# Sixteen gate columns moved out of a padded projection group, and VectorE's low halves of four groups spread between other work

## The edit

The 16 gate columns of group 5 are added on the chip, by one GpSimd instruction, into the zero columns 48 to 63 of the first query head (block 6, after both blocks have landed), and the second half of group 5 (the gate columns and zeros) is no longer multiplied: `quarters(5)` is 2. From group 6 to group 14 the quarters sit two buffers further on. The gate product `gk_up` reads 64 rows, 48 of them against zero weights, waits for the evacuation of group 6 and is issued before the third quarter of group 7 (`HALF + 2`) rather than between groups 6 and 7. On VectorE the low halves of groups 6 to 9, which were done four in a row, are placed one by one between the other work.

```diff
+HALF, GKD, GKD_ROW = 5, 16, 48
+        def quarters(i):
+            return range(2 if i == HALF else 4)
+        def quarters_before(i):
+            return 4 * i - (2 if i > HALF else 0)
+        def place(i, m):
+            return (m + 2) % 4 if HALF < i < N_IN else m
...
@@ SyncE, loads of the weight blocks
+                    if n == HALF + 2:
+                        sp.wait_ge(gkd_moved, 1)
                     sp.wait_ge(*freed(N_IN if n == Q_LOAD else n - 2))
...
@@ TensorE, split_products
-                for m in range(4):
+                for m in quarters(i):
+                    if i == HALF + 2 and m == 2:
+                        gk_up()
...
@@ TensorE, gk_up
-                pe.wait_ge(mixed, 6)
+                pe.wait_ge(proj_out, 7)
-                    mm = pe.matmul(PS[:, 5, b * 256:(b + 1) * 256], SM[0:16, W_GK + b * P:W_GK + (b + 1) * P], FM[0:16, 11, :],
+                    mm = pe.matmul(PS[:, 5, b * 256:(b + 1) * 256], SM[0:64, W_GK + b * P:W_GK + (b + 1) * P], FM[0:64, 11, :],
...
@@ TensorE, order
                 group(6)
-                gk_up()
                 kk_spread()
                 group(7)
...
@@ ScalarE
-                act.wait_ge(w_done, 4 * i - 3 + m)
-                act.copy(EH[:, m, :], whole_block(SPLIT[i])[:, m * 512:(m + 1) * 512]).then_inc(w_hi, 1)
+                act.wait_ge(w_done, quarters_before(i) - (0 if i == N_IN else 3 - m))
+                act.copy(EH[:, place(i, m), :], whole_block(SPLIT[i])[:, m * 512:(m + 1) * 512]).then_inc(w_hi, 1)
...
                 elif g == 6:
+                    act.copy(FM[0:64, 11, :], ps[0:64, 0, :])
...
@@ VectorE, order
                 kk_max()
+                for m in range(3):
+                    w_low(6, m)
                 keys_scaled()
-                w_lows(6)
+                w_low(6, 3)
+                w_low(7, 0)
                 kk_turned()
+                w_low(7, 1)
                 mix(5)
+                w_low(7, 2)
                 bonus()
-                w_lows(7)
+                w_low(7, 3)
+                kk_units()
                 gla_biases()
-                kk_units()
-                rows_of_a()
-                w_lows(8)
+                w_low(8, 0)
+                w_low(8, 1)
+                dve.wait_ge(exp_ready, 1)
+                for c in range(2):
+                    rows_of_a(c)
+                w_low(8, 2)
+                rows_of_a(2)
+                w_low(8, 3)
+                w_low(9, 0)
                 gla_gates()
+                w_low(9, 1)
                 columns_of_b()
-                w_lows(9)
+                w_low(9, 2)
+                columns_decayed(BT)
+                w_low(9, 3)
+                columns_decayed(KT)
+                link(dve.tensor_tensor(STAT[:, 28:31], STAT[:, 28:31], E1[:, :, 0, 128], ALU.mult))
+                dve.sem_inc(ab_ready, 1)
                 w_lows(10)
...
@@ GpSimd
+                pool.wait_ge(*loaded(HALF))
+                pool.wait_ge(*loaded(HALF + 1))
+                pads = RING[:, 0, 0:1024].rearrange("p (d n) -> p d n", d=DC)[:, :, GKD_ROW:64]
+                gkd = RING[:, 1, 1024:2048].rearrange("p (d n) -> p d n", d=DC)[:, :, 0:GKD]
+                pool.tensor_tensor(pads, pads, gkd, ALU.add).then_inc(gkd_moved, 1)
```

More of the change, by code:

```diff
@@ L79 @@
 NC = sum(CAND_ROWS)
-XC_PIECES, SM_PIECES, ROW_PIECES = 7, 2, 3
+XC_PIECES, SM_PIECES, ROW_PIECES = 7, 4, 3
+HALF, GKD, GKD_ROW = 5, 16, 48
 N_PIECES = XC_PIECES + SM_PIECES + ROW_PIECES
@@ L286, in trunk @@
         w_hi, w_lo, w_done = sem("w_hi"), sem("w_lo"), sem("w_done")
+        gkd_moved, kkn_read = sem("gkd_moved"), sem("kkn_read")
         q_out, sc_done, sc_out = sem("q_out"), sem("sc_done"), sem("sc_out")
@@ L302, in trunk @@
         ring_landed = [ring0_landed, ring1_landed]
+        def quarters(i):
[4 more added lines that the diff above has]
+            return (m + 2) % 4 if HALF < i < N_IN else m
         def lows_made(i, m):
-            return w_lo, 4 * i + m + 1
+            return w_lo, quarters_before(i) + m + 1
         def freed(n):
             if n in SPLIT:
-                return lows_made(SPLIT.index(n), 3)
+                return w_lo, quarters_before(SPLIT.index(n) + 1)
             return res_done, n - N_IN + 1
@@ L324, in group_done @@
         def group_done(n):
-            return w_done, 4 * SPLIT.index(n) + 4
+            return w_done, quarters_before(SPLIT.index(n) + 1)
         def u_lows_made(m, j, few):
@@ L355, in param_piece @@
                 if i < SM_PIECES:
-                    w = N_SMALL // SM_PIECES
-                    s = slice(w * i, w * (i + 1))
-                    dma = sp.dma_start(SM[:, s], small[l, :, s])
+                    to, rows_of, s = ((slice(0, P), slice(0, P), slice(0, 384)), (slice(0, P), slice(0, P), slice(384, W_GK)),
+                                      (slice(0, GKD_ROW), slice(GKD, 64), slice(W_GK, N_SMALL)), (slice(GKD_ROW, 64), slice(0, GKD), slice(W_GK, N_SMALL)))[i]
+                    dma = sp.dma_start(SM[to, s], small[l, rows_of, s])
                 elif i < SM_PIECES + XC_PIECES:
@@ L475, in split_products @@
             def split_products(i, bank, k=None):
-                for m in range(4):
+                for m in quarters(i):
+                    if i == HALF + 2 and m == 2:
+                        gk_up()
                     pe.wait_ge(*lows_made(i, m))
-                    w_hi_m = EH[:, m, :].rearrange("p (c n) -> p c n", c=4)
-                    w_lo_m = EL[:, m, :].rearrange("p (c n) -> p c n", c=4)
+                    w_hi_m = EH[:, place(i, m), :].rearrange("p (c n) -> p c n", c=4)
+                    w_lo_m = EL[:, place(i, m), :].rearrange("p (c n) -> p c n", c=4)
                     o = PS[:, bank, m // 2 * 256:(m // 2 + 1) * 256]
@@ L496, in split_rows @@
                         pe.wait_ge(*lows_made(i, m))
-                        w_hi_m = EH[:, m, :].rearrange("p (c n) -> p c n", c=2)
-                        w_lo_m = EL[:, m, :].rearrange("p (c n) -> p c n", c=2)
+                        w_hi_m = EH[:, place(i, m), :].rearrange("p (c n) -> p c n", c=2)
+                        w_lo_m = EL[:, place(i, m), :].rearrange("p (c n) -> p c n", c=2)
                         for c in range(2):
@@ L1094, in w_high @@
             def w_high(i, m):
-                act.wait_ge(w_done, 4 * i - 3 + m)
-                act.copy(EH[:, m, :], whole_block(SPLIT[i])[:, m * 512:(m + 1) * 512]).then_inc(w_hi, 1)
+                act.wait_ge(w_done, quarters_before(i) - (0 if i == N_IN else 3 - m))
+                act.copy(EH[:, place(i, m), :], whole_block(SPLIT[i])[:, m * 512:(m + 1) * 512]).then_inc(w_hi, 1)
             def w_split(i):
                 landed(i)
-                for m in range(4):
+                if i == HALF + 1:
+                    act.wait_ge(gkd_moved, 1)
+                for m in quarters(i):
                     w_high(i, m)
@@ L1119, in evac_group @@
                         act.wait_ge(mixed, g - 1)
-                    ins = act.copy(RAW[:, g % 2, :, 1:257], ps)
+                    n = 1 if g == HALF else 2
+                    ins = act.copy(RAW[:, g % 2, 0:n, 1:257], ps[:, 0:n, :])
                 elif g == 6:
+                    act.copy(FM[0:64, 11, :], ps[0:64, 0, :])
                     ins = act.mul(GQK[:, 0:2, :], ps, float(GDK) ** -0.5)
@@ L1134, in u_split @@
                 if first and m < 4:
-                    act.wait_ge(w_done, 4 * len(SPLIT) - 3 + m)
+                    act.wait_ge(w_done, quarters_before(len(SPLIT)) - 3 + m)
                 else:
@@ L1302, in _ @@
                 evac_group(8)
-                act.wait_ge(ab_ready, 1)
+                act.wait_ge(kkn_read, 1)
                 for i in range(NT):
@@ L1526, in w_low @@
             def w_low(i, m):
-                dve.wait_ge(w_hi, 4 * i + m + 1)
-                dve.tensor_tensor(EL[:, m, :], whole_block(SPLIT[i])[:, m * 512:(m + 1) * 512], EH[:, m, :].bitcast(F32), ALU.subtract).then_inc(w_lo, 1)
+                dve.wait_ge(w_hi, quarters_before(i) + m + 1)
+                dve.tensor_tensor(EL[:, place(i, m), :], whole_block(SPLIT[i])[:, m * 512:(m + 1) * 512], EH[:, place(i, m), :].bitcast(F32), ALU.subtract).then_inc(w_lo, 1)
             def w_lows(i):
-                for m in range(4):
+                for m in quarters(i):
                     w_low(i, m)
@@ L1539, in mix @@
                 r = RAW[:, g % 2, :, :]
-                link(dve.tensor_tensor(TMP[:, 0:2, :], r[:, :, 0:256], r[:, :, 1:257], ALU.subtract))
-                for b in range(2):
+                blocks = 1 if g == HALF else 2
+                link(dve.tensor_tensor(TMP[:, 0:blocks, :], r[:, 0:blocks, 0:256], r[:, 0:blocks, 1:257], ALU.subtract))
+                for b in range(blocks):
                     n = 2 * g + b
[L1543 to L1547, removed]
```

(13 more changed lines are left out.)

## The computation

```python
for l in range(2):
    h = rms_norm(x, norm_mix[l])              # x: 256 x 1024
    z = h @ w_in[l]                           # columns split per head group
    z_ret, z_rwkv, z_gla = split(z)
    o = concat([retention(z_ret), rwkv7(z_rwkv, ...), gla(z_gla, gla_gk_up[l], ...)])
    x = x + o @ w_out[l]
    x = x + peer_ffn(rms_norm(x, norm_ffn[l]), ...)
# in gla: q and k are 4 heads of 48 columns, gk_d is 16 columns
# gk = log_sigmoid(gk_d @ gk_up + gk_bias) / 16
```

## Where the time went without the edit

| | |
|---|---|
| time, median of 3 | 2025.55 us |
| profiled execution, its own time | 2026.53 us |
| its span in the trace | 2024.7 us |
| TensorE (PE) busy | 2000.3 us, 99% |
| VectorE (DVE) busy | 1425.9 us, 70% |
| ScalarE (ACT) busy | 1343.6 us, 66% |
| GpSimd (POOL) busy | 402.8 us, 20% |
| chain that ended last | PE 95%, DVE 2%, ACT 2%, DMA 1% |

### One profiled run, no edit

The page is one execution under the profiler, slowest core; times in us unless marked ns, Lnnn a source line. Parts: engine busy times, 40 slices in busy tenths (PEclk is TensorE's granted clock), DMA queues, the critical chain, the costliest instruction groups (busy, mean ns, idle before and its releaser), DMA issues.

```text
span 2024.7 us, 47242 instructions
## 1 busy us (share of the span) xinstructions
PE 2000.3 (99%) x15700; PEld 1833.0 (91%) x15700; DVE 1425.9 (70%) x3078; ACT 1343.6 (66%) x3166; POOL 402.8 (20%) x358
## 2 busy tenths in 40 slices
PE   8999999999999999999999999999999999999998
PEld 8997999999999888888899979999999998888886
DVE  6864589688887666666678554987888876666666
ACT  6742566999999555555576335679999985555554
POOL 0333066322222000000004310763222210000000
PEclk9999999999999999999999999999999999999999
DMA  6422445444444556555543124554444445555554
GB/s 232 141 85 77 165 155 184 162 163 158 164 166 159 190 206 229 197 194 187 195 158 126 65 84 167 174 181 165 166 158 156 163 166 190 198 192 188 195 197 156
DMA packets 49622, 336.76 MB, mean 166 GB/s; under 512 B 5760, under 2 KB 8448, under 8 KB 9600
## 3 DMA queue, kind: packets, MB, share of 16 engines
q1 hardware_dynamic: 49536, 335.62, 48.4%
HBM read 334.54 MB, written 1.05 MB: 166 GB/s over the span
## 4 chain that ended last, share of the span: by engine, by line
PE 95%; DVE 2%; ACT 2%; DMA 1%; issue 0%; ACTq 0%; DVEq 0%
PE ps L916 12%; PE ps L917 12%; PE ps L918 12%; PE ps L947 11%; PE ps L948 11%; PE ps L946 11%; PE ps L486 3%; PE ps L487 3%; PE ps L488 3%; PE ps L926 1%; PE ps L927 1%; PE ps L843 1%; PE ps L502 1%; PE ps L504 1%; PE ps L503 1%; PE ps L619 1%
## 5 line engine op out<-in xcount | busy, mean ns | idle before, releaser
L916 PE MATMUL ps<-h_t_hi,expert_hi 128*128 128x256 f32 x2048 | 590.7, 288 | 0.3
L917 PE MATMUL ps<-h_t_lo,expert_hi 128*128 128x256 f32 x2048 | 578.5, 282 | 0.0
L918 PE MATMUL ps<-h_t_hi,expert_lo 128*128 128x256 f32 x2048 | 578.3, 282 | 0.0
L2133 POOL TENSOR_TENSOR expert_lo<-w_ring,expert_hi 128x512 fp32r<-128x512 f32 x204 | 285.9, 1410 | 684.4 <-ACT expert_hi L1138 683.7
L916 PEld LDWEIGHTS ps<-h_t_hi,expert_hi 128*128 128x128 f32 x2048 | 391.7, 191 | 1.2 <-ACT ps L1149 0.6
L946 PE MATMUL ps<-expert_hi,act_hi 128*128 128x512 f32 x1008 | 392.1, 389 | 0.0
L947 PE MATMUL ps<-expert_lo,act_hi 128*128 128x512 f32 x1008 | 392.1, 389 | 0.0
L948 PE MATMUL ps<-expert_hi,act_lo 128*128 128x512 f32 x1008 | 392.1, 389 | 0.0
L917 PEld LDWEIGHTS ps<-h_t_lo,expert_hi 128*128 128x128 f32 x2048 | 392.0, 191 | 0.0
L918 PEld LDWEIGHTS ps<-h_t_hi,expert_lo 128*128 128x128 f32 x2048 | 391.6, 191 | 0.0
L1138 ACT CAST expert_hi<-w_ring 128x512 fp32r<-128x512 f32 x512 | 307.7, 614 | 85.7 <-PE ps L918 67.7
(11 more groups left out here) (330 smaller groups left out, 3149.8 us busy)
## 6 DMA issues: line engine op xcount, KB each, us to landing
w_ring<-u_t SPq DMA_DIRECT2D x128, 1024.0 KB, 4.9
w_ring<-v_t SPq DMA_DIRECT2D x128, 1024.0 KB, 4.9
w_ring<-w_in SPq DMA_DIRECT2D x30, 1024.0 KB, 5.0
w_ring<-w_q SPq DMA_DIRECT2D x16, 1024.0 KB, 5.0
w_ring<-w_out SPq DMA_DIRECT2D x6, 1024.0 KB, 4.9
big<-xconst SPq DMA_DIRECT2D x14, 238.0 KB, 7.3
big<-w_out SPq DMA_DIRECT2D x2, 1024.0 KB, 4.9
big<-keys SPq DMA_DIRECT2D x2, 1024.0 KB, 6.2
```

Source lines behind the costliest of these rows:

```text
L916: pe.matmul(o, w_hi[:, c, :], HTH[:, d, :], start=d == 0, stop=False)
L917: pe.matmul(o, w_hi[:, c, :], HTL[:, d, :], start=False, stop=False)
L918: mm = pe.matmul(o, w_lo[:, c, :], HTH[:, d, :], start=False, stop=d == DC - 1)
L2133: pool.tensor_tensor(EL[:, m % 4, :], RING[:, m // 4, (m % 4) * 512:(m % 4 + 1) * 512], EH[:, m % 4, :].bitcast(F32), ALU.subtract).then_i ...
```

## Forecast, written ahead of the run

TensorE was taken to bound the kernel where the change acts. Per layer -2.9 + 2.0 + 2.4 + 1.5 = +3.0 us, twice +6.0, gave 2031.5 us, range 2021 to 2036.

## Measured

Slower: a run takes 0.59% more time than it did.

The changed kernel takes 2038.04 us (median of 4 runs, 2037.01 to 2038.55) against 2025.82 us before: slower by 12.2 us, ratio 1.0059, interval 1.0046 to 1.0072. The forecast was slower by 6 us, 2031.5 with a range up to 2036; the side was right and the time lies outside the range. The profiled execution took 2038.39 us. Single executions differ by the length of stretches in which TensorE's clock is at half; the medians are used throughout.

What follows compares the result with a forecast made beforehand.

Steps and rivals of the forecast that it cites:

- The halved group saves 2.9 us: Group 5 on TensorE: keeping two quarters of four removes half of 5.84 us, so 2.9 us per layer.
- The key norms come late, 2.0 us: After group 5: VectorE makes low half (7, 0) before turning the key norms, leaving TensorE 2.0 us idle.
- Group 8 loses 2.4 us: Group 8: later gate chain delays roundings; VectorE does rows of A between low halves, TensorE 2.4 us idle.
- Group 9 loses 1.5 us: Group 9: gates (2.3 us) and 0.93 us products stand between low halves, costing TensorE about 1.5 us more.
- Nothing further down: Behind group 9: the forecast's sum per layer had no term for any later stage.
- The other side that the forecast named: Norms and low halves come before TensorE needs them, nothing stalls: 2019.7 us; chance of faster 0.15.

## Looking back

### Why the change made the kernel slower, and where the forecast fell short

The main cause is the order of VectorE's low halves in groups 8 and 9 (a low half is one of the four `expert_lo` subtractions of a group, without which TensorE cannot multiply that quarter). With those alone put back to four in a row behind the other work, and everything else of the change kept, the kernel took 2029.7 us instead of 2038.0: 8.3 of the 12.2 us lost. With group 9 alone put back it took 2033.9 us. The changed kernel was 2038.04 us against 2025.82 before (ratio 1.0059, interval 1.0046 to 1.0072).

How it works: in the trace VectorE's instructions follow the order of the program, so one that waits holds all behind it. In the changed kernel VectorE comes to group 8's first low half with the rows of A (`rows_of_a`) still undone, and stands there 3.87 us, since ScalarE rounds group 8 only behind the gate's absolute value, exponential and logarithm. The rows that used to fill that time now come between group 8's low halves, and TensorE waits 1.06 and 0.44 us for them. In group 9 the gates and the products with the decays stand between the low halves, and TensorE waits 0.92, 1.33 and 0.49 us.

The forecast said: the halved group saves 2.9 us per layer, waits at the key norms, group 8 and group 9 cost 2.0, 2.4 and 1.5, in sum +3.0 and twice +6. The step that failed is the term for group 9: it was put at 1.5 us per layer and measured 3.9. Point by point, with what the first layer's trace shows:

- **The halved group saves 2.9 us.** Right as a change of TensorE's work: group 5 took 3.15 us from its first product to group 6's (46.72 to 49.87) instead of 6.00, so 2.85 less. The gain is on the path in the new order: with the whole group multiplied again the kernel took 2047.1 us, 9.1 more than the changed one. That is more than twice 2.9; in that run the clock was also at half in group 7 and for twice as long in group 9.
- **The key norms come late, 2.0 us.** Right: the first low half of group 7, now ahead of the norms, holds VectorE for 2.57 us behind the root and the decays, and TensorE starts the norms at 57.48, 7.61 us behind the start of group 6, whose products need 5.84: 1.8 us.
- **Group 8 loses 2.4 us.** Right in place and size: 7.84 us instead of 5.84, and 0.2 more ahead of it.
- **Group 9 loses 1.5 us.** This is the term that was mis-sized: 11.22 us from the end of group 8 to the level behind group 9, where it had been 7.30, so 3.9. VectorE's first and last low half of the group started 6.86 us apart (75.22 to 82.08); the forecast's own pieces, three low halves of 0.63, gates of 2.3 and two products of 0.93, make 6.05, so 0.8 us was missed there. A little over half of it is the products: they took 1.37 and 0.95 us, and in the kernel before the three products of this kind had taken 0.93, 1.25 and 1.36, so 0.93 was the shortest of three. Why a product takes 0.93 us in one place and 1.37 in another stays open. And behind the waits TensorE's clock was granted at 0.50 from 82 to about 85.3 us, with products 0.21 us apart instead of 0.12, which cost 1.1 us; the forecast took every duration from a profile in which the clock had stayed at 1.00 in this stage. Of the other 0.5 us some 0.4 is counting: set at the starts that the trace shows, the forecast's pieces make 1.9 us and not 1.5 (the last low half would be there at 82.0, TensorE at 79.2 if it never waited, so 2.8 us, less 0.9 us of small gaps that the stage had before).
- **Nothing further down.** Missed by a small amount: VectorE came later to a level of the GLA decay, for which TensorE waited 0.7 us.

With the measured terms the sum is -2.9 + 1.8 + 2.2 + 3.9 + 0.7 = +5.7 us per layer, and the first layer's products behind group 14 indeed start 5.8 us later (124.53 before, 130.35 after). Behind the same stage of the second layer TensorE is 11.9 us later (1100.03 before, 1111.96 after), which is the whole difference of the two profiled executions.

The other side that the forecast named, in which nothing stalls and the kernel takes 2019.7 us, did not come: TensorE waited 6.5 us for VectorE in the first layer, where it had no such wait before.

On the clock, the Trainium skill tells in "TensorE: Matmul & The Clock Gate" (section "A second HAM failure mode: psum-queue depth-cycling") of another kernel, in which short idle spells between groups of matmuls came often enough to make the clock swing between its levels, and in which throughput suffered. This trace agrees in that no wait in the stage is longer than 1.64 us, and the clock was at 0.50 for some 3 us in each layer.

The rival cause, the gate product moved into the middle of group 7, is not what made the changed kernel slow: issued before the first quarter instead, it gave 2037.4 us, 0.7 less. But it goes a long way to explain why the halved group gained nothing in VectorE's old order either. With that order and all else as changed the kernel took 2030.9 us, since VectorE stood 3.92 us for that product and TensorE then 2.0 us at group 9; with the product early and the gate biases behind the key units as well, 2025.8 us, level with before (ratio 1.0004, interval 0.9991 to 1.0016). There TensorE's saved 2.9 us are for the most part a wait of 1.95 us at group 6 for VectorE. The whole gain of the halved group was thus not had in any order tried. Which order would have it stays open, and also why single executions of one kernel differ in how long the clock stays at half.

### What to carry to other kernels

When an engine's work is spread out so that another engine is served sooner, ask at each new place whether the operand is there when the engine arrives; if it is not, everything behind it in program order waits too, and the work that had filled the gap comes back as a delay between the next operands. Read it as two timelines side by side: the time at which the quarter is rounded, and the time at which the consumer needs it. And when a profile with the clock at full is used to price new idle time on TensorE, leave room for the clock as well: here it was 1.1 of the 3.9 us lost at group 9.

### What the hardware showed that was not expected

The falls of the granted clock did not go by the length of the last wait. With VectorE's old order a wait of 1.95 us at group 6 left the clock at 1.00 in the first layer, and the same wait (1.95 us) in the second was followed by 0.50. With groups 8 and 9 alone put back, a wait of 1.99 us at group 9 was followed by 0.50 in the first layer and not in the second. In the changed kernel 0.92, 1.33 and 0.49 us were enough, and with group 9 alone put back it fell in group 8 instead, behind 1.06 and 0.44 us.

The falls also differ between executions of one kernel. With the new order and the early gate product the profiled execution took 2047.7 us, where the median of that kernel is 2037.4. Its clock was at half from about 79.5 to 86.3 us in the first layer, and again from about 1175 to 1199 us, far behind the stage of the change. On its page, which cuts the span into 40 slices of 51.1 us and gives the clock in tenths, that second fall is the one slice that stands out, from 1176 us on (in the changed kernel all 40 are at 9):

```profile
PEclk9999999999999999999999979999999999999999
```

There TensorE came from a run of small products (64 rows, 32 or 64 columns), with no wait above 0.20 us between 1150 us and the fall. The same work, from one group of transposes to the next (L853), took 41.8 us there and 31.0 us in the changed kernel, whose clock stayed at 1.00 in it: this second fall alone is as large as the gap to the median.
